# Layer two's expert rows added up in SBUF by matrix products instead of in DRAM by scatters, experts gathered and turned in pairs

**Profile.** How to read it: one execution, slowest core, us unless ns; L and a number is a source line. 1 busy time by engine, 2 the same in 40 slices (tenths; PEclk the granted TensorE clock), 3 DMA queues, 4 the chain that set the end, 5 groups by cost and what they waited for, 6 DMA issues and landing times. The chain is left out here.

```text
span 1883.5 us, 23218 instructions
## 1 busy us (share of the span) xinstructions
PE 1639.5 (87%) x9453; PEld 837.8 (44%) x9453; DVE 661.2 (35%) x1349; ACT 524.6 (28%) x887; POOL 208.6 (11%) x223
## 2 busy tenths in 40 slices
PE   5999969669999999999978999999759978787874
PEld 2777748423333333333357877877523322222221
DVE  4666774521221222212155665565421111010111
ACT  5677773200110111101153544545300000000001
POOL 1000010000000010010010423422101000000000
PEclk8999989879999999999978999999879999999997
DMA  9454441799999999999751000004699999999997
GB/s 365 174 202 160 179 179 79 291 370 415 401 410 391 406 395 395 406 382 404 274 201 67 1 0 0 0 0 168 225 351 406 398 403 409 399 410 399 412 406 292
DMA packets 92085, 528.63 MB, mean 281 GB/s; under 512 B 11875, under 2 KB 20176, under 8 KB 36448
## 3 DMA queue, kind: packets, MB, share of 16 engines
q1 hardware_dynamic: 80704, 489.84, 64.8%
q0 software_dynamic: 11296, 37.58, 7.1%
HBM read 504.21 MB, written 23.17 MB: 280 GB/s over the span
## 5 line engine op out<-in xcount | busy, mean ns | idle before, releaser
L772 PE MATMUL wide<-sb_ring_x,sb_xT 128*64 128x512 f32 x1136 | 268.9, 616 | 36.4 <-DMA sb_ring_x<-moe_w_up 35.4
L1642 DVE TENSOR_TENSOR sb_hid<-wide,sb_sg 128x512 f32<-128x512 f32 x32 | 22.1, 692 | 616.2 <-ACT sb_sg L1237 311.0
L772 PE MATMUL wide<-sb_ring,sb_xT 128*64 128x512 f32 x912 | 213.5, 611 | 27.5 <-DMA sb_ring<-moe_w_up 25.6
L1237 ACT ACTIVATE sb_sg<-wide 128x512 f32<-128x512 f32 x32 | 19.1, 598 | 668.5 <-PE wide L780 341.4
L772 PEld LDWEIGHTS wide<-sb_ring_x,sb_xT 128*64 128x64 f32 x1136 | 77.8, 141 | 213.4 <-issue 136.5
L812 PE MATMUL duo<-sb_ring_x,sb_hidT 128*64 128x512 f32 x592 | 138.3, 600 | 9.4 <-DMA sb_ring_x<-moe_w_down 9.2
L1966 POOL DMA_INDIRECT stream<-sb_ye,sb_idx_t x30 | 43.1, 1436 | 901.9 <-DVE sb_ye L1665 901.9
L772 PEld LDWEIGHTS wide<-sb_ring,sb_xT 128*64 128x64 f32 x912 | 62.8, 139 | 165.4 <-issue 109.8
L1988 POOL TENSOR_TENSOR sb_prob<-sb_prob,sb_asum 128x768 f32<-128x768 f32 x64 | 93.9, 1466 | 186.2 <-DVE sb_asum L1840 186.2
L1657 DVE SCALAR_TENSOR_TENSOR sb_ye<-duo,sb_gate_t,sb_gffn 64x512 f32<-64x512 f32 x30 | 22.3, 742 | 204.4 <-PE duo L822 103.6
L1257 ACT ACTIVATE sb_ye<-duo 64x512 f32<-64x512 f32 x30 | 17.8, 595 | 271.6 <-PE duo L822 146.8
(11 more groups left out here) (350 smaller groups left out, 2609.6 us busy)
## 6 DMA issues: line engine op xcount, KB each, us to landing
sb_ring_x<-moe_w_up SPq DMA_DIRECT2D x142, 1024.0 KB, 15.4
sb_ring<-moe_w_up SPq DMA_DIRECT2D x114, 1024.0 KB, 18.7
sb_ring_x<-moe_w_down SPq DMA_DIRECT2D x80, 1024.0 KB, 19.1
sb_ring<-moe_w_down SPq DMA_DIRECT2D x48, 1024.0 KB, 16.0
sb_ring<-ada_w SPq DMA_DIRECT2D x40, 1024.0 KB, 6.9
sb_ring<-lru_w_in SPq DMA_DIRECT2D x8, 1024.0 KB, 9.2
sb_ring_x<-ada_w SPq DMA_DIRECT2D x8, 1024.0 KB, 7.4
sb_ring<-lru_w_out SPq DMA_DIRECT2D x4, 1024.0 KB, 6.5
```

The costliest lines, as they stand in the source:

```text
L772: ins = mm(wide[n * CAPL:(n + 1) * CAPL, s, :], xT[:, k, 0:CAPL], w[:, at:at + BANK], start=k == 0, stop=k == KD - 1)
L1237: ins = fn(sg[:], wide[:, 0, :], ACT.Silu)
L1642: ins = v.tensor_tensor(hid[:], wide[:, 1, :], sg[:], ALU.mult)
```

**Old kernel.**

| what | value |
|---|---|
| median of 3 runs | 1888.65 us (1885.55 to 1889.36) |
| profiled execution: its own time | 1885.29 us |
| its span in the profile | 1883.5 us |
| TensorE busy (matmul) | 1639.5 us, 87% |
| VectorE, ScalarE, GpSimd busy | 661.2, 524.6, 208.6 us |
| mean DMA rate over the span | 281 GB/s |
| granted TensorE clock, mean | 0.95 of full speed |
| VectorE, 64x512 times gate times modulation (L1657) | 742 ns each |
| VectorE, 128x512 product of two tiles, one in PSUM (L1642) | 692 ns each |

**Computes.**

```python
def ec_moe(h, router, w_up, w_down):          # h (1, 512, 1024) in layer 1
    cap = 2 * T // 16                         # 64 rows per expert
    aff = softmax(h @ router)
    gate, idx = lax.top_k(swapaxes(aff, 1, 2), cap)
    xg = h[bidx, idx]                         # (1, 16, 64, 1024)
    up = einsum('becd,edf->becf', xg, w_up)   # (1024, 2048) per expert
    hid = silu(up[..., :1024]) * up[..., 1024:]
    y = einsum('becf,efd->becd', hid, w_down) * gate[..., None]   # (1024, 1024) per expert
    return zeros_like(h).at[bidx, idx].add(y)
...
    x = x + g1 * o_lat
    x = x + g2 * ec_moe(modulate(rmsnorm(x, norm_ffn[i]), s2, sc2), ...)
return rmsnorm(x, norm_final)
```

**Patch.** In layer two only:

- Two experts are gathered at once (128 rows, `xg1`), turned by one set of 8 transposes, and scaled and shifted by 8 VectorE operations into `xT1`. The up and down products themselves are as before.
- The stream stays in SBUF (`x_b`). It is neither stored to DRAM before the experts nor read back after them, and there are no scatters.
- The scaled rows of two experts are written to `ye1` (128 rows). ScalarE copies them to `ye_hi` (the part that float32r keeps), VectorE subtracts to get `ye_lo`. `pick` (128 x 512) has a one where row r of the pair belongs to token t, otherwise zero. For each of 4 token tiles and 2 halves, TensorE multiplies `pick` with `ye_hi` and `ye_lo` into one PSUM bank, and VectorE adds the bank to `x_b`. The 16 products of a pair are put behind the four chunks of the down products of the next even expert.
- The last pair is added behind the last down product, by 8 products in plain float32, and the squares of the final norm follow tile by tile. GpSimd and ScalarE scale the first two output tiles, VectorE the other two.
- The new tiles take the place of ring slot 8, so layer two's experts use 18 slots.

```diff
-    opened(range(RING, NCH))
+    SLOTS1 = [j for j in range(NCH) if j != RING]
+    opened(SLOTS1[RING:])
     WO_SLOTS = (4, 5)
     opened(WO_SLOTS)
     for slot in range(NCH):
         free_at[slot] = now + (2 if slot < 4 or slot in WO_SLOTS else 1 if slot < RING else 0 if slot in EARLY else 3)
     now += 3
-    queue(expert_order(1), range(NCH))
+    queue(expert_order(1), SLOTS1)
...
-        st, (x_f, xo_f) = phase(("x_f", [P, TLT, D], F32), ("xo_f", [P, TLT, D], F32))
+        st, (_, ye1, ye_hi, pick, place_of, xg1, xT1, hid1, hidT1, gffn1) = phase(
+            ("keep_x1", [P, TLT, D], F32), ("ye1", [P, D], F32), ("ye_hi", [P, D], F32R), ("pick", [P, TL], F32R),
+            ("place_of", [P, TL], F32), ("xg1", [P, D], F32), ("xT1", [P, KD, P], F32), ("hid1", [P, BANK], F32),
+            ("hidT1", [P, 4, P], F32), ("gffn1", [P, D], F32))
         st.close()
+        st, (_, ye_lo) = phase(("keep_x1l", [P, TLT, D], F32), ("ye_lo", [P, D], F32R))
+        st.close()
+        xo = ring[:, 0:2, :].rearrange("p a (t n) -> p (a t) n", n=D)
+        squared = ring[:, 2, 0:D]
+        rows_in, sig, hidn, hidnT = [xg, xg1], [sg, hid1], [hid, hid1], [hidT, hidT1]
+        LAST = [(0, 1), (1, 1), (0, 0), (1, 0), (2, 1), (3, 1), (2, 0), (3, 0)]
         landed = [sem(f"landed{s}") for s in range(NCH)]
...
                         sp.dma_start(router[:, lay, :, 0:E], moe_router[lay].rearrange("(k p) e -> p k e", p=P)).then_inc(s_router, 16)
-            sp.wait_ge(s_scat[1], 32 + 16 * E)
             for t in range(TLT):
-                sp.dma_start(x_f[:, t, :], stream[t * P:(t + 1) * P, :]).then_inc(s_x0[t], 16)
-            for t in range(TLT):
-                sp.wait_ge(s_fin, t + 1)
-                sp.dma_start(out_d[t * P:(t + 1) * P, :], xo_f[:, t, :]).then_inc(s_out, 16)
+                if t < 2:
+                    sp.wait_ge(s_finp, t + 1)
+                else:
+                    sp.wait_ge(s_fin, t + 1)
+                sp.dma_start(out_d[t * P:(t + 1) * P, :], xo[:, t, :]).then_inc(s_out, 16)
             sp.wait_ge(s_out, 16 * TLT)
...
                     if before is not None:
                         pe.wait_ge(s_hidT, done + before)
                     for part in range(2):
                         for k in range(4):
-                            ins = turn(turned[:, part, k * MT:(k + 1) * MT], xg[0:MT, (4 * part + k) * P:(4 * part + k + 1) * P])
+                            ins = turn(turned[:, part, k * MT:(k + 1) * MT], rows_in[lay][0:MT, (4 * part + k) * P:(4 * part + k + 1) * P])
                         ins.then_inc(s_xgtr, 1)
                 def up(e, first):
...
+                def add_rows(p, t):
+                    if t == 0:
+                        pe.wait_ge(s_ylo, p + 1)
+                    for n in range(2):
+                        i = 2 * (TLT * p + t) + n
+                        if i >= 2:
+                            pe.wait_ge(s_added, i - 1)
+                        half = slice(n * BANK, (n + 1) * BANK)
+                        mm(wide[:, 2 + n, :], pick[:, t * P:(t + 1) * P], ye_hi[:, half], start=True, stop=False)
+                        mm(wide[:, 2 + n, :], pick[:, t * P:(t + 1) * P], ye_lo[:, half], start=False, stop=True).then_inc(s_acc, 1)
+                def add_last_rows():
+                    for j, (t, n) in enumerate(LAST):
+                        pe.wait_ge(s_ye[1], 2 * E - n)
+                        pe.wait_ge(s_added, TLT * (E - 2) + j - 1)
+                        mm(wide[:, 2 + j % 2, :], pick[:, t * P:(t + 1) * P].bitcast(F32), ye1[:, n * BANK:(n + 1) * BANK],
+                           start=True, stop=True).then_inc(s_acc, 1)
                 def down(e):
                     lat, both = (duo[:, 0, :], duo[:, 1, :]) if e < E - 1 else (wide[:, 0, :], wide[:, 1, :])
                     pe.wait_ge(s_hidT, done + e + 1)
-                    if e < E - 1:
-                        pe.wait_ge(s_ye[lay], e + 1)
+                    if lay == 0 and e < E - 1:
+                        pe.wait_ge(s_ye[0], e + 1)
+                    elif 1 <= e < E - 1:
+                        pe.wait_ge(s_ye[1], 2 * e)
                     for h in range(2):
                         for c in (2 * h, 2 * h + 1):
                             arrived(("down", lay, e, c))
                             w = ring_at(("down", lay, e, c)).rearrange("p (r n) -> p r n", r=2)
...
                                              w[:, r, n * BANK:(n + 1) * BANK], start=c == 0 and r == 0, stop=c == 3 and r == 1)
                             if lay == 1:
                                 ins.then_inc(used[place["down", lay, e, c][0]], 1)
+                                if e >= 2 and e % 2 == 0:
+                                    add_rows(e // 2 - 1, c)
                         if lay == 0:
                             for c in (2 * h, 2 * h + 1):
...
                 for i in range(E - 2):
                     up(i + 1, False)
-                    turn_rows(i + 2, i + 1)
+                    if lay == 0 or i % 2 == 0:
+                        turn_rows(i + 2, i + 1)
                     down(i)
-                    turn_hid(i + 1, i * 2 + 6)
+                    turn_hid(i + 1, i * 2 + 6 if lay == 0 else i // 2 * 2 + 4)
                 up(E - 1, False)
                 down(E - 2)
-                turn_hid(E - 1, 2 * E)
+                turn_hid(E - 1, 2 * E if lay == 0 else E)
                 down(E - 1)
+                if lay == 1:
+                    add_last_rows()
...
                 for i in range(E - 2):
                     silu(i + 1)
-                    output_rows(i)
+                    if lay == 0:
+                        output_rows(i)
...
-            for t in range(TLT):
-                act.wait_ge(s_x0[t], 48)
-                chain.step(fn(xo_f[:, t, :], x_f[:, t, :], ACT.Square, accum_out=stat[:, 0, t:t + 1]))
+            def last_squares(t):
+                act.wait_ge(s_added, TLT * (E - 2) + LAST.index((t, 0)) + 1)
+                chain.step(fn(squared, x_b[:, t, :], ACT.Square, accum_out=stat[:, 0, t:t + 1]))
                 fn(stat[:, 1, t:t + 1], stat[:, 0, t:t + 1], ACT.Sqrt, bias=eps[:, 0:1], scale=1.0 / D).then_inc(s_rms, 1)
+            def last_scale(t):
+                act.wait_ge(s_fin, t + 1)
+                act.wait_ge(s_gain, t + 1)
+                fn(xo[:, t, :], xo[:, t, :], ACT.Identity, scale=stat[:, 2, t:t + 1]).then_inc(s_finp, 1)
+            fn(mx[:, 0, 0:1], eps[:, 0:1], ACT.Sqrt)
+            last_squares(0)
+            last_squares(1)
+            last_scale(0)
+            last_squares(2)
+            last_squares(3)
+            last_scale(1)
...
+                for j in range(RING, NCH) if lay == 0 else SLOTS1[RING:]:
                     if lay == 0 or j not in EARLY:
                         mark(used[j], 1)
+            def pick_rows(p):
+                v.tensor_scalar(pick[:], place_of[:], pair_idx[:, p:p + 1], None, ALU.is_equal)
+            def added(i, t, n, bank):
+                half = slice(n * BANK, (n + 1) * BANK)
+                dve.wait_ge(s_acc, i + 1)
...
-                M, s = CAP[lay], 2 * lay + 1
-                parts = [(0, CAPL, 2 * s)] + ([(CAPL, M, 2 * s + 1)] if lay == 0 else [])
-                made = []
-                for lo, hi, a in parts:
+                if lay == 1:
+                    ones = hid1[:]
+                    chain.step(v.memset(ones, 1.0))
+                    v.tensor_tensor_scan(place_of[:], ones, ones, -1.0, ALU.mult, ALU.add)
+                    v.tensor_copy(gate_t[CAPL:P, :], gate_t[0:CAPL, :])
+                    chain.step(v.tensor_copy(pair_idx[:], pair_u[:]))
+                    pick_rows(0)
+                    return
+                M, made = CAP[0], []
+                for lo, hi, a in ((0, CAPL, 2), (CAPL, M, 3)):
                     for dst, at in ((mod_a, a), (mod_b, 7 + a)):
                         made.append(v.tensor_copy(dst[:, :, lo:hi], cols[:, at, :].unsqueeze(2).to_broadcast([P, KD, hi - lo])))
...
-                chain.step(v.tensor_tensor(idx_t[0:CAPL, :], ahead[:, 1, :], b_i, ALU.add))
+                if lay == 0:
+                    chain.step(v.tensor_tensor(idx_t[0:CAPL, :], ahead[:, 1, :], b_i, ALU.add))
+                else:
+                    v.tensor_tensor(pair_u[0:CAPL, :], ahead[:, 1, 0:E:2], merged[:, 2, E:2 * E:2], ALU.add)
+                    chain.step(v.tensor_tensor(pair_u[CAPL:P, :], ahead[:, 1, 1:E:2], merged[:, 2, E + 1:2 * E:2], ALU.add))
                 mark(s_sel, 1)
                 open_experts(lay)
...
+                def pair_rows(p):
+                    for part in range(2):
+                        dve.wait_ge(s_xgtr, (E + p) * 2 + (part + 1))
+                        for k in range(4 * part, 4 * part + 4):
+                            ins = v.tensor_scalar(xT1[:, k, :], turned[:, part, (k % 4) * P:(k % 4 + 1) * P],
```

(118 more changed lines are left out.)

53 lines of the change are left out of this document (26 added, 27 removed).

**After the run.** Change in run time: -1.5%.

| | before | after |
|---|---|---|
| median | 1887.10 us (4 runs, 1884.08 to 1889.36) | 1859.26 us (4 runs, 1855.62 to 1861.22) |
| ratio | | 0.9851 (95%: 0.9828 to 0.9874) |
| profiled execution: time, span | 1885.29, 1883.5 us | 1860.76, 1859.0 us |
| HBM written, read | 23.17, 504.21 MB | 16.88, 502.37 MB |

The kernel is faster by 27.8 us, 1.5%. The forecast was 1868 us: the direction held, the measured time lies at the lower edge of the range, and the gain of 20 us was forecast too small.

A forecast was written before the change was run, and what follows sets the result against it. The prediction took the DMA engines to bound the kernel from about 1400 us to the last landing at 1859.7 us. It summed -13 us until that landing and -7 us after it to about -20 us: 1868 us, between 1859 and 1877.

The forecast's parts named there:

- The scatters: Layer two's expert stage, until the last landing: 15 scatters, 3.93 MB on the software queue, cost 17 us by bytes and go.
- The gathered bytes stay: Software queue, until the last landing: the gathers move the same bytes as before, so no gain was forecast from them.
- One slot fewer: Weight ring, read as full when TensorE starts: one chunk less, 1 MB at 404 GB/s, costs 2.6 us.
- TensorE's later start: Start of the expert stage: a gather of 128 rows instead of 64 may start TensorE 1 us later.
- The stores left out save nothing: Before layer two's experts: leaving out the stores to DRAM gains nothing, since the ring fills anyway.
- The end behind the last landing: From the last w_down chunk's landing to the kernel's end: about 17 us instead of 23.8, saving 7 us.
- rest of the down products: First term behind the last landing: down products still to run, 2.0 us.
- VectorE until the first product: Second term behind the last landing: work on VectorE, 1.5 us.
- the last pair's products and adds: Third term behind the last landing: eight products and adds in step at about 0.85 us, 7 us.
- square, root and scale: Fourth term behind the last landing: square, root and scale, 3 us.
- store: Last term behind the last landing: the store, 3 us.
- Split products and VectorE's adds waiting for each other: Expert pairs: 2 us waits in eight steps, TensorE behind the stream, about 1903 us; chance of slower 0.05.

**Why the forecast gain was too small.**

The main cause of the measured 27.8 us: less of the DMA engines' time in layer two's expert stage goes to anything but weights. From the issue of the first gather to the landing of the last weights it took 484.9 us before and 460.8 after (1376.92 to 1837.7 us), 24.1 less. In the same 370 us of the two traces, 1440 to 1810 us, 143.02 MB of weights came before and 152.90 MB after. Two things made room: the scatters are gone, and rows gathered 128 at a time displace fewer weights than rows gathered 64 at a time.

**The scatters, forecast at 17 us: right in size.** With the 15 scatters ahead of the last landing left out of the kernel before, and nothing else changed, the stage became 17.3 us shorter and the time fell from 1885.71 to 1870.03 us. Put back into the kernel after, with nobody waiting for them, they cost 13.8 us, and the stage was 15.1 us longer. About half of the weights that they displace is due to the adding: adding scatters displaced 0.465 to 0.518 MB each, plain writes of the same rows 0.248, their own bytes. The plain writes cost 5.7 us by the medians and 10.2 by the stage's length. That the forecast came so near was partly luck: it shared out the software queue's 32 us by bytes, which gives scatter and gather 1.1 us each, where the traces give a scatter 1.30 us of that queue's time and a gather of 64 rows 0.89.

**"The gathered bytes stay": this step failed.** The bytes did stay, but not their price. With each gather of 128 rows split into two of 64, the kernel after took 1873.93 us instead of 1859.26, though the bytes were the same. In the kernel before without scatters, from 1440 to 1810 us, the weights lost to 12 gathers of 64 rows are 155.52 - 149.24 = 6.28 MB, 0.52 MB each (155.52 MB is what the kernel after moved in 370 us, weights and rows), twice the 0.262 MB that one carries. A gather of 128 rows leaves no dip in the rate: no slice of 3 us around two of them is below 404 GB/s, where each gather of 64 rows brought the lowest slice to between 318 and 351. For the 14 gathers of 64 rows behind the start of the stage that is 14 x 0.26 = 3.7 MB, about 9 us, for which the prediction had nothing. A hint stood in the rows of the kernel before: the software queue took 32 us for 7.60 MB, 4.2 us per MB, the weight queue 433 us for 178.01 MB, 2.4 us per MB, so its transfers, gathers too, might be dear. But that row mixes scatters and gathers, and it doesn't hold the whole price. A gather of 64 rows took 0.89 us of its own queue's time, where its bytes at the weights' 2.40 us per MB are 0.63; the larger part is in the other queue, whose weights took 2.43 us per MB beside such gathers (98.2% of 370 us for 149.24 MB) and 2.40 without (99.3% for 152.90). The scatters put back into the kernel after left that figure at 2.39: their price is all in their own queue.

Why 64 rows cost double isn't shown by an experiment of its own. A fixed price for each transfer isn't it: a gather of 128 rows and a plain write of 64 are one transfer each too, and neither leaves a dip, where a loss of 0.26 MB is 87 GB/s of a slice of 3 us. "SBUF — State Buffer" of the Trainium skill, section "Door 1: The DMA port swizzle", says that a transfer's bandwidth depends on how many of 16 SBUF ports its partitions reach, and that partitions 0 to 63 reach only 8 of them. By that rule, an estimate, with a weight stream that fills all 16, 0.262 MB written through 8 ports displace 0.52 MB; the traces agree (0.52 MB for a gather into 64 partitions, no loss beyond its bytes for one into 128). The plain writes, which read 64 partitions and displaced only their bytes, show that the doubling doesn't hold for the reading side here. Two halves gathered one behind the other, into partitions 0 to 63 and 64 to 127, didn't make up for each other: they displaced 6.48 MB in 10 gathers, 0.65 MB each. The section "Can I just issue two DMAs to hit both halves?" of the same page of the Trainium skill says that two such transfers at once are hardly faster than one; that agrees. Why it was 0.65 MB here and not 0.52 stays open.

**One slot fewer, forecast at 2.6 us: right in size.** The kernel before on 18 slots measured a ratio of 1.0015 (1.0002 to 1.0028), 0.4 to 5.3 us, and its stage was 3.0 us longer. That it is lost as one chunk at the start wasn't seen: by 1440 us the weights weren't fewer (39.91 MB instead of 39.60), the missing 0.80 MB were missing later.

**TensorE's later start, forecast at 1 us: nothing.** The first gather of 128 rows landed in 6.79 us (7.82 for the 64 before); scaling the turned rows took 1 us longer; from the gather's issue to the first product it took 10.7 us, and 10.9 before. Over all traces first gathers of 128 rows landed in 6.42 to 7.96 us and those of 64 in 6.58 to 7.82, so the gain of 1 us on the gather is no more than the spread.

**The stores left out save nothing: not tested alone.** The ring did stand nearly full at the start of the stage in both kernels: from 1384 to 1386 us, just ahead of the first up products, the DMA share was 0.15 before and 0.05 after.

**The end behind the last landing, forecast at 17 instead of 23.8 us: this step failed too.** It takes 21.3 us (1837.7 to 1859.0), so it gave 2.5 us and not 7. The terms, forecast and measured: rest of the down products 2.0 and 3.1; VectorE until the first product 1.5 and 0.8; the last pair's products and adds 7 and 6.7; square, root and scale 3 and 5.5; store 3 and 5.2. The first was too small because the seventh pair's split products (4 x 1.13 us, one group behind each chunk of expert 14) held TensorE up just as the stream ended: with that addition left out the distance was 2.0 us. They are hidden in the middle of the stage only. The fourth was too small because ScalarE scaled an output tile (1.15 us) before it squared the last two, and because VectorE scales two output tiles one behind the other (1.28 us each), of which the forecast held one. The last was too small because three of the four output tiles of 512 KB were issued between 1852 us and 1854.2 us and shared the engines (1.5 MB at about 400 GB/s are 3.9 us); in the kernel before the four were issued over 4.1 us, and each landed in 2.6.

**Split products and VectorE's adds waiting for each other, 16 us a pair, named as the strongest way to a slower kernel: did not happen.** In the chain the four split products behind a chunk take 1.13 us, 4.5 us a pair, and TensorE was busy 83 us of 100 with the DMA share at 1.01 (1600 to 1700 us).

The sum by the runs: scatters -17.3, gathers -9 (an estimate from the displaced weights), slot +2, end -2.5, together about -27; measured -27.8 by the medians (by the ratio's interval -24 to -32), where the prediction had -20. The traces bear it out: with the scatters left out of the kernel before, the stage up to the last landing took 467.5 us, in the kernel after 460.8, and the 6.8 us between them are close to the gathers' 9 less the slot's 2. The two profiled executions themselves are only 24.5 us apart, since the first gather was issued 2.1 us later in the one after (1376.92 instead of 1374.86 us); over all eight traces that point lies between 1372.04 and 1376.92 us.

**What to carry to other kernels.**

Where a stage is bound by the DMA engines, price every transfer beside the main stream by the weights it displaces and not by its bytes: here a 256 KB gather into 64 partitions and a 256 KB scatter that adds each cost 0.5 MB of weights, a plain write 0.25, and a gather into 128 partitions its bytes. So try pairing up half-height gathers first: it is a much smaller change than keeping the sum in SBUF, and may be worth a third of this gain or more (9 us by the displaced weights, 14.7 when the pairing alone was taken back; the pairing alone in the kernel before wasn't run). Work hidden under the stream reappears where the stream ends: keep the last chunk's neighbourhood free of it (1.1 us here).

**What the runs showed of the hardware.**

- A gather of 128 rows lands hardly later than one of 64: at the start of the stage 6.79 against 7.82 us, in the middle a median of 8.8 us against 9.3 for the halves gathered one behind the other and 9.0 in the kernel before. Only with the scatters left out did a gather of 64 rows land sooner there, in 7.8 us.
- The busy share of the DMA engines stays full while the rate drops. In the kernel after with gathers of 64 rows, a stretch with two gathers and one without:

```profile
1523.00:1530.00 7.00, 6.47 (x27) 2.51 (x28) 3.72 (x6) 0.00 (x0) 0.00 (x0) 1.00 1.02 315
1540.00:1550.00 10.00, 7.75 (x32) 1.94 (x32) 0.00 (x0) 0.00 (x0) 0.00 (x0) 1.00 1.01 421
```

  Share 1.02 at 315 GB/s and 1.01 at 421: a full share doesn't say that the bytes flow, the last column does.

- The granted clock over 1600 to 1700 us rose from 0.97 to 1.00, with TensorE busy 83 us instead of 78; in that stretch an up product took 603 to 604 ns in the mean, where it had taken 629 to 645. Where the clock was 1.00 in both kernels, 32 down products took the same time: 7.0 us before (from 1420.56 us) and 7.1 after (from 1833.65 us).
